# Another order for three kinds of attention heads and the projections beside them

**Profiler page.** One profiled execution on the slowest core, in us unless ns is written; L12 is line 12 of the kernel. 1 busy time (PEld: TensorE's weight loads), 2 busy tenths in 40 slices (PEclk: granted clock), 3 DMA queues, 4 the chain that ended last, 5 costly groups with the idle time before them and its releaser, 6 DMA issues. The chain is left out here.

```text
span 3188.3 us, 35115 instructions
## 1 busy us (share of the span) xinstructions
PE 3106.0 (97%) x14878; PEld 2482.6 (78%) x14878; DVE 1503.5 (47%) x2274; ACT 1016.5 (32%) x1500; POOL 317.8 (10%) x244
## 2 busy tenths in 40 slices
PE   9989999999999999999999999999999999999998
PEld 7656778877656787878888888878787876778887
DVE  3566333344565334343323224566767675543333
ACT  3363322233453223242121124343333323332222
POOL 1432100004423000000000001010101011000000
PEclk9989999999989999999999999999999999999999
DMA  5103433222105422221211112121212123222222
GB/s 186 53 19 141 160 142 117 92 85 86 40 29 192 152 100 84 93 107 57 77 53 67 60 60 100 53 83 57 83 57 83 57 83 136 93 86 100 93 99 73
DMA packets 44828, 285.75 MB, mean 90 GB/s; under 512 B 5135, under 2 KB 5151, under 8 KB 19200
## 3 DMA queue, kind: packets, MB, share of 16 engines
q1 hardware_dynamic: 42192, 269.76, 23.6%
q0 software_dynamic: 2480, 13.74, 1.2%
HBM read 277.17 MB, written 6.32 MB: 89 GB/s over the span
## 5 line engine op out<-in xcount | busy, mean ns | idle before, releaser
L720 PE MATMUL ps<-A1h,whi 128*128 128x512 f32 x2288 | 906.0, 396 | 29.1 <-DVE wlo L1535 12.6
L721 PE MATMUL ps<-A1l,whi 128*128 128x512 f32 x2288 | 894.0, 391 | 0.0
L722 PE MATMUL ps<-A1h,wlo 128*128 128x512 f32 x2288 | 893.8, 391 | 0.0
L1535 DVE TENSOR_TENSOR wlo<-wraw,whi 128x2048 fp32r<-128x2048 f32 (+2 forms) x216 | 454.3, 2103 | 261.8 <-ACT whi L1106 261.6
L720 PEld LDWEIGHTS ps<-A1h,whi 128*128 128x128 f32 x2288 | 431.8, 189 | 128.0 <-issue 18.3
L1106 ACT ACTIVATE whi<-wraw 128x2048 fp32r<-128x2048 f32 (+2 forms) x216 | 375.5, 1739 | 484.3 <-PE ps L722 482.2
L722 PEld LDWEIGHTS ps<-A1h,wlo 128*128 128x128 f32 x2288 | 431.1, 188 | 91.2
L721 PEld LDWEIGHTS ps<-A1l,whi 128*128 128x128 f32 x2288 | 431.7, 189 | 88.3 <-issue 2.2
L1714 DVE TENSOR_TENSOR SIL<-SIL,ps 128x512 f32<-128x512 f32 (+1 forms) x110 | 69.7, 634 | 586.5 <-PE ps L722 505.5
L1274 ACT ACTIVATE SIL<-ps 128x512 f32<-128x512 f32 (+1 forms) x110 | 61.0, 554 | 714.3 <-PE ps L722 714.3
L1896 DVE SCALAR_TENSOR_TENSOR CA<-YIN,vec,CA 128x512 f32<-128x512 f32 x240 | 180.2, 751 | 7.3
(11 more groups left out here) (376 smaller groups left out, 4437.0 us busy)
## 6 DMA issues: line engine op xcount, KB each, us to landing
wraw<-wstream SPq DMA_DIRECT2D x159, 1024.0 KB, 4.8
MW<-wstream SPq DMA_DIRECT2D x36, 1024.0 KB, 4.9
wraw<-wstream SPq DMA_DIRECT2D x42, 768.0 KB, 4.3
wraw<-wstream SPq DMA_DIRECT2D x34, 640.0 KB, 3.8
wraw<-wstream SPq DMA_DIRECT2D x4, 960.0 KB, 4.9
hk<-gd POOLq DMA_DIRECT2D x1, 2560.0 KB, 14.5
X<-xT SPq DMA_DIRECT2D x4, 512.0 KB, 7.1
sx<-X POOLq DMA_DIRECT2D x1, 2048.0 KB, 6.9
```

The lines of the kernel that those rows point to most:

```text
L720: mm(o, l[0], r[0], start=start, stop=False)
L721: mm(o, l[0], r[1], start=False, stop=False)
L722: return mm(o, l[1], r[0], start=False, stop=stop)
L1535: tt(wlo[i_ % 2][:, 0:n], wraw[i_ % 2][:, 0:n], raw(whi[i_ % 2][:, 0:n]), SUB).then_inc(ev("lo", i_).by(dve_wlo), 1)
```

**Old kernel.**

| | before |
|---|---|
| time, median of 3 | 3191.71 us (3191.62 to 3194.47) |
| the profiled execution: its time, its span | 3190.07 us, 3188.3 us |
| TensorE (PE) busy | 3106.0 us, 97% |
| VectorE (DVE) busy | 1503.5 us, 47% |
| ScalarE (ACT) busy | 1016.5 us, 32% |
| GpSimd (POOL) busy | 317.8 us, 10% |
| mean granted TensorE clock | 0.985 |

**Task.**

```python
proj = x @ w_in
# first kind (A), 6 heads of 64: columns 0:1152. Three windows with dilations, mixed by their
# log-sum-exps, which is one softmax over all keys with a table as bias and log of the count in it
oA = softmax(qA @ kA.T * 64**-0.5 + table_A) @ vA
# two-map kind (B), 4 heads: columns 1152:1920. Two causal softmax maps of 32 features, subtracted
oB = softmax(q1 @ k1.T * 32**-0.5 + bias) - lam * softmax(q2 @ k2.T * 32**-0.5 + bias)
oB = rms_norm(oB @ vB, subln_g) * (1 - lam_init)
# third kind (C), 6 heads: columns 1920:2336, latents cq (256), ckv (128) and kr (32)
q = rms_norm(cq, q_norm_g) @ w_uq        # 6 x (64 + 32 rotary)
kv = rms_norm(ckv, kv_norm_g) @ w_ukv    # 6 x (64 keys + 64 values)
oC = softmax(cat(q_n, rope(q_r)) @ cat(k_n, rope(kr)).T * 96**-0.5) @ vC   # causal
h = layer_norm(alpha * x + cat(oA, oB, oC) @ w_o)
x = layer_norm(alpha * h + (silu(h @ w_gate) * (h @ w_up)) @ w_down)
```

**Change tried.** The two-map heads come first, with the first kind's query, key and value projections beside them; then the first kind, with the key latent, the query latent and the third kind's up-projections beside it; then the third kind as before. Ahead of attention stand the two-map kind's projections (three panels) where the first kind's (five panels) stood. The panel of the keys' and values' up-projection is split in two. The first kind's values are summed in two halves, the first copied and the second added. The first kind's head outputs now go straight into the split form for the output projection, the two-map outputs through a buffer `HB`. The first kind's panels and those of the two-map kind are split by VectorE, `cq` by GpSimd. Buffers move to fit.

```diff
     for l in range(DEPTH):
+        t = cols(1152, 4)
+        for i in range(2):
+            panel(("qkB", l, i), "w_in", l, range(8), t[2 * i:2 * i + 2])
+        panel(("vB", l), "w_in", l, range(8), cols(1664, 2))
         t = cols(0, 6)
...
-    def projections():
+    def first_kind():
+        for n in range(3):
+            put("prep", "qkA", n)
+            for i in range(2):
+                yield from tile("qkA mm", n, i)
+                yield
+                put("qkA out", n, i)
+                yield
+        for i in range(2):
+            put("prep", "vA", i)
+            for s in range(4):
+                put("vA mm", i, s)
+                yield
+                put("vA out", i, s)
+                yield
+
+    def third_kind():
+        put("prep", "ckv")
+        yield from tile("ckv mm", 0)
+        yield
+        put("ckv out")
+        yield
+        for k, beside in enumerate((None, "latent", "latent mid", "latent out")):
+            put("ckv mm", 1, 2 * k, 2 * k + 2)
+            if beside:
+                put(beside, "kv")
+            yield
+        put("k turned")
         put("prep", "cq")
         for i in range(2):
-            yield from tile("cq mm", i)
-            yield
+            for k in range(0, 8, 2):
+                put("cq mm", i, k, k + 2)
+                if (i, k) == (0, 2):
+                    put("k rope")
+                yield
             put("cq out", i)
             yield
...
+        put("prep", "uk")
+        for hp in range(3):
+            put("kc mm", hp)
+            put(("latent", "latent mid", "latent out")[hp], "q")
             yield
+            put("kc out", hp)
             yield
...
         put("prep", "uq")
         for h in range(6):
             put("uq mm", h)
             yield
             put("uq out", h)
             yield
...
-                for k in range(5):
-                    while k > 2 and k - 3 not in heads_done:
+                for n, k in enumerate((3, 4, 0, 1, 2)):
+                    while k < 3 and k not in heads_done:
                         yield
...
-    kinds = {"A": (6, to_ha, projections(), 2.2), "B": (4, sub_norm, third_kind(), 1.65), "C": (6, to_heads, out_of_two(), 1.45)}
-    items = [(kd, h, i) for kd in "ABC" for p in range(0, kinds[kd][0], 2) for i in range(4) for h in (p, p + 1)]
+    kinds = {"B": (4, sub_norm, first_kind(), 3.0), "A": (6, to_ha, third_kind(), 2.0), "C": (6, to_heads, out_of_two(), 1.45)}
+    items = [(kd, h, i) for kd in "BAC" for p in range(0, kinds[kd][0], 2) for i in range(4) for h in (p, p + 1)]
...
-                   + [k for l in range(DEPTH) for k in [("ckv", l), ("qkB", l, 0), ("qkB", l, 1), ("vB", l), ("uq", l), ("ukv", l)]
+                   + [k for l in range(DEPTH) for k in [("ckv", l), ("cq", l), ("uk", l), ("uq", l), ("uv", l)]
...
             for l in range(DEPTH):
-                for n in range(3):
-                    two(panel("qkA", l, n), opIn[l], (0, 1), [("qkA", l, 2 * n), ("qkA", l, 2 * n + 1)])
+                for n in range(2):
+                    two(panel("qkB", l, n), opIn[l], (0, 1), [("qkB", l, n, 0), ("qkB", l, n, 1)])
                     if l == 0 and n == 0:
                         tables()
-                bs = [OB.take("vA", l, st) for st in range(4)]
-                for i in range(2):
-                    tokens(panel("vA", l, i), opIn[l], 4 * i, 4 * i + 4, bs)
+                tokens(panel("vB", l), opIn[l], 0, 8, [OB.take("vB", l, st) for st in range(4)])
                 if l == 0:
                     turn_tables()
```

More of the change, by code:

```diff
@@ L64, in weight_plan @@
             panel(("vA", l, i), "w_in", l, range(4 * i, 4 * i + 4), cols(768, 3))
-        panel(("cq", l), "w_in", l, range(8), cols(1920, 2))
         kr = list(range(2304, 2336))
         panel(("ckv", l), "w_in", l, range(8), cols(2176, 1) + [[-1] * 64 + kr + kr[16:] + kr[:16]])
-        t = cols(1152, 4)
-        for i in range(2):
-            panel(("qkB", l, i), "w_in", l, range(8), t[2 * i:2 * i + 2])
-        panel(("vB", l), "w_in", l, range(8), cols(1664, 2))
+        panel(("cq", l), "w_in", l, range(8), cols(1920, 2))
         uq = []
@@ L82, in weight_plan @@
             vn.append(list(range(128 * h + 64, 128 * h + 128)) + list(range(128 * h + 192, 128 * h + 256)))
-        panel(("ukv", l), "w_ukv", l, range(1), kn + vn)
+        panel(("uk", l), "w_ukv", l, range(1), kn)
+        panel(("uq", l), "w_uq", l, range(2), uq)
+        panel(("uv", l), "w_ukv", l, range(1), vn)
         for f, n in ((0, 3), (3, 3), (6, 2)):
@@ L241, in third_kind @@
             yield
[L242 to L247, removed]
+        put("prep", "uv")
         for s in range(4):
@@ L270, in to_ha @@
         put("ha out", c)
+        heads_done.add(c)
         yield
     def sub_norm(c):
-        for part in range(6):
+        for part in range(4):
             put("sub", c, part)
-            if part < 5:
+            if part < 3:
                 yield
-        heads_done.add(c)
     def to_heads(c):
@@ L537, in build @@
         VB = sb("VB", [128, 4, 256], T0 + 26)
-        QC = sb("QC", [96, 6, 512], T0)
-        KC = [sb("KCa", [96, 3, 512], T0 + 12), sb("KCb", [96, 3, 512], 80)]
-        VC = sb("VC", [128, 4, 384], 64)
+        QC = sb("QC", [96, 6, 512], T0 + 18)
+        KC = [sb(f"KC{h}", [96, 512], (74, 90)[h % 2] + h // 2 * 2) for h in range(6)]
+        VC = sb("VC", [128, 4, 384], T0 + 30)
         LQ = (sb("LQh", [128, 2, 512], T0 + 30, F32R), sb("LQl", [128, 2, 512], T0 + 34, F32R))
@@ L545, in build @@
         PT = sb("PT", [128, 2, 13, 128], T0 + 52)
[L546 to L549, removed]
+        HB, SBS, SBR = sb("HB", [128, 2, 512], T0 + 65), sb("SBS", [128, 512], T0 + 69), sb("SBR", [128, 512], T0 + 75)
+        LRK, LRQ = sb("LRK", [128, 512], T0 + 40), sb("LRQ", [128, 2, 512], T0 + 34)
         HID = (sb("HIDh", [128, 6, 512], T0, F32R), sb("HIDl", [128, 6, 512], T0 + 12, F32R))
@@ L582, in build @@
         PRs = Ring([Cell(PP[:, i, :]) for i in range(4)], uses, clock)
-        PR2 = Ring([Cell(sb(f"PQ{i}", [128, 512], kb)[:, :]) for i, kb in enumerate((74, 76, 78, 90))], uses, clock)
+        PR2 = Ring([Cell(sb(f"PQ{i}", [128, 512], kb)[:, :]) for i, kb in enumerate(T0 + 30 + 2 * i for i in range(4))], uses, clock)
         SILs = Ring([Cell(SIL[:, i, :]) for i in range(2)], uses, clock)
@@ L701, in build @@
         maps = {"A": 1, "B": 2, "C": 1}
-        pairs_of = [(kd, p) for kd, n in (("A", 3), ("B", 2), ("C", 3)) for p in range(n)]
+        pairs_of = [(kd, p) for kd, n in (("B", 2), ("A", 3), ("C", 3)) for p in range(n)]
         column = {}
@@ L817, in turn_tables @@
             def turn_tables():
-                for h in range(10):
+                for h in FLIPS:
                     b = PB.take("flip", h)
@@ L888, in attention @@
                         e.wait_ge(b.before, ev("sub sq", l, x[0]), ev("mats"))
-                        mm(b.ap, half, TA[:, 2, :], start=True, stop=True).then_inc(b.full.by(product), 1)
+                        mm(b.ap, half, SBS[:, :], start=True, stop=True).then_inc(b.full.by(product), 1)
                     elif what == "cq mm":
@@ L893, in attention @@
                         tile(("ckv", l), x[0], opIn[l], x[1], x[2], ("ckv", l, x[0]))
-                    elif what == "qkB mm":
-                        tile(("qkB", l, x[0]), x[1], opIn[l], x[2], x[3], ("qkB", l, x[0], x[1]))
+                    elif what == "qkA mm":
+                        tile(("qkA", l, x[0]), x[1], opIn[l], x[2], x[3], ("qkA", l, x[0], x[1]))
                     elif what == "latent" and x[0] == "q":
-                        sum_of(AB, ("lat", l, "q"), 512, [(TA[:, 2 * c, :], ev("lat sq", l, c), None) for c in range(2)])
+                        sum_of(AB, ("lat", l, "q"), 512, [(TA[:, 1 + c, :], ev("lat sq", l, c), None) for c in range(2)])
                     elif what == "latent":
                         sum_of(AB, ("lat", l, "kv"), 512, [(TA[:, 0, :], ev("lat sq", l, 2), None)])
[L900 to L910, removed]
+                    elif what == "vA mm":
+                        i, st = x
+                        p = panel("vA", l, i)
+                        b = AB.hold("vA", l, i, st)
+                        e.wait_ge(b.before)
+                        for k in range(4):
+                            last = mm3(b.ap[:, 0:384], opIn[l].at(4 * i + k, 128 * st, 128 * st + 128), p.block(k, 0, 3), k == 0, k == 3)
+                        last.then_inc(b.full.by(product), 1)
+                        used(p, b.full)
                     elif what == "uq mm":
@@ L1182, in attention @@
                             ACT.Copy, bias=0.0, scale=1.0).then_inc(b.free.by(act_out), 1)
[L1183 to L1190, removed]
+                    elif what in ("ha out", "oc out"):
+                        kd, c = ("A", x[0]) if what == "ha out" else ("C", 5 + x[0])
+                        b = ZB.of("o", l, kd, x[0])
```

(100 more changed lines are left out.)

111 lines of the change are left out of this document (43 added, 68 removed).

**After the run.** New time over old: 0.9962, so close to no change.

The changed kernel takes 3180.64 us (median of 5 runs, 3178.9 to 3181.3) against 3191.71 us before (5 runs, 3190.6 to 3194.5): 11.1 us less, a ratio of 0.9962 with a 95% interval of 0.9948 to 0.9977. The forecast was 38 us less.

The account below looks back on a forecast made before the run. TensorE, busy 97% of the span, was taken as the bound. About 45 us of idle and lost clock plus a few us of small gaps, less about a quarter, gave a 38 us gain: 3154 us, range 3136 to 3182.

Parts of the forecast that it names:

- the two-map stage: Layer one, 163 to 222 us: TensorE busy 49.39 of 59 us at mean clock 0.74, called the weak place; layer two repeats it.
- the weight splitting: VectorE takes on splitting the first kind's weights in the two-map stage, claimed to be then long enough for it.
- The start of the program: Claimed nearly neutral: hk table lands at 43.3 us, its turning matmuls start at about 44 us instead of 60.3.
- about 45 us in all: Recoverable on TensorE: 9.6 us idle plus 12.8 us clock in layer one, 8.9 plus 13.3 us in layer two.
- about a quarter: Deduction from the recoverable time; third-kind query chain beside the quicker first kind was said to hold up the softmax.
- few us of the small gaps: Small gaps around the two-map stages, claimed to give back a few us besides the about 45 us.
- the chain ScalarE, VectorE, GpSimd: Turned part of each third-kind query: ScalarE, VectorE, two GpSimd steps of 1.27 and 1.26 us; the next head waits.
- the third kind's small up-projections: In the old two-map stage, claimed to leave TensorE too thin, with idle time and low clock.
- The other side: First kind's stage falls into low clock and waits, VectorE overfills the new two-map stage: about 3205 us; slower given 0.05.

**Why the prediction was wrong.**

The change won 19 to 20 us and gave 7 to 8 of them back: moved beside the quicker first kind, the rotation of the third kind's queries (the "turn") became a ring over ScalarE and GpSimd that set the pace of the stage. With a second pair of buffers for it the changed kernel took 3172.5 us instead of 3180.6. The forecast, 38 us less, had counted too much as won and too little as lost.

**What was right.** I said that the two-map stage, where TensorE was busy 49 of 59 us at a clock of 0.74, would fill up beside the first kind's projections. It did: 70.00 of 70 us busy at 1.00 in layer one and 70.34 of 72 in layer two, about 15 and 13 us won. (All such losses are estimates: length of a stretch minus TensorE's busy time times its granted clock.) VectorE, with the weight splitting added, was busy 35.6 of 70 us and not overfull. The start of the program was neutral within half a us, as said; the table's turning matmuls start at 45.7 us, where I had estimated 44.

**The step that failed: how much comes back, "about 45 us in all", less "about a quarter".** By the estimate from the traces, the stretches that the 45 us were read from gave back 28.6, the "few us of the small gaps" about 5, as the 38 us need beside the 45, and the first kind's stage lost 23 us more than before, where the quarter allowed about 12. That makes 10.8 us, against 11.1 measured. Three things were behind the two wrong terms.

First, the window, 17 of the 45 us. I put all idle time and lost clock between 163 and 222 us (858 and 918 in layer two) on the two-map stage. The third kind's first scores stand at 206.3 and 898.9 us in that trace, so the last 16 us of each window are the third kind's start, where about 8.5 and 8.4 us are lost. The new order of the first two kinds hardly touches this: after the change it loses 6.9 and 7.4 us, and in layer one of the changed kernel with the query turn left out it still loses 7.3 us at a clock of 0.68. In these windows the two-map stages had 14.2 + 13.5 = 27.7 us to give, not 45; another 2.8 us lay ahead of them, since their first scores stand at 151 and 844 us.

Second, and this is what the change itself lost, the turn of the third kind's queries in its new place. I had named the chain ScalarE, VectorE, GpSimd, said that the next head waits for it and that it holds up the softmax, and let it cost "a quarter". The mechanism was right and the size was not. GpSimd's sum of one head let ScalarE copy the next, and that copy let GpSimd start; VectorE's product ran beside GpSimd's and was not in the ring. Moved beside the first kind, whose items are quick, the ring set the pace of the stage: one head in 4.05 us, with one item of the softmax per head, TensorE busy 16.55 of 24 us at 0.86 and about 9.8 us lost in those 24 us alone. A second pair of buffers, which takes only the wait of one head for the last out, brought the changed kernel from 3180.6 to 3172.5 us, and the same pair in the kernel before brought 0.3 us. With the turn left out the changed kernel took 3153.4 us (27.3 us less), the kernel before 3172.1 us (20.0 us less). So the new order made the turn dearer by 7 to 8 us, and without that it is worth 19 to 20 us: 3172.1 - 3153.4 = 18.8 us without the turn in both kernels, 3192.4 - 3172.5 = 19.9 us with the second pair of buffers in both. The gain of 11.1 us is that sum: 19 to 20 won, 8 given back to the ring.

Third, the rest of the turn. Its other 19 to 20 us were paid before and after alike, so they are no loss of the change, but they are the reason why the first kind's stage could not take over full: in layer one it lost 15.8 us after and 3.7 before. With the turn left out TensorE ran 173 to 192 us at full clock and lost 1.6 us. In the old place the turn cost as much: without it the two-map stage of the kernel before lost 7.8 us in layer one and not 15.4. So about half, in layer one, of what the prediction laid on "the third kind's small up-projections" there came with the turn of their results, and the change moved it along.

**The other side, as the prediction put it,** was that the first kind's stage would fall into low clock and waits as the two-map stage had, at about 3205 us. Half of it came: a clock of 0.86 and 0.80 in the stretches at its end, 0.81 in layer two, while VectorE did not overfill the two-map stage. Too little matmul work, the reason given, made the clock low but did not cost the time. With each query up-projection computed twice (72 matmuls more) the clock there was 1.00, and the time 3181.7 us, within the spread of the runs of 3180.6: the ring set the pace, and a faster clock between its waits won nothing.

The measured 3180.6 us lies just inside the stated range, which reached to 3182; that is its width and not its reasoning. Its low end, 3136 us, would have been a gain of 56 us, more than the sum had counted at all. The forecast of 3154 us is by chance the time of the changed kernel without the turn (3153.4). That is not a confirmation: that kernel does less work.

**What stays open.** The 19 to 20 us of the turn that do not hang on the buffers are 1.6 us for each of 12 heads. Per head the turn has 0.59 us more on ScalarE, 0.69 us on VectorE and 2.55 us on GpSimd. Letting VectorE's step start without ScalarE's copy, on top of the second pair of buffers, did not help (3174.4 us against 3172.5), so it is probably not that wait; that run also freed the product's bank later. GpSimd's work beside VectorE's, below, is a part that the trace shows and no run priced. Nor is it shown which part of the change wins the 19 to 20 us: the order, the rates at which the other work is handed out (3.0 and 2.0 pieces per item for 2.2 and 1.65), and the engines that split the panels changed together, and no run took them apart.

**What to carry to other kernels.**

Cut the windows of a profile where the stage changes, by the first instruction that reads the next stage's tiles, before counting what a stage could give back. Work that is moved beside quicker items brings its own latency: compare the ring's length per piece with the time per item of the new place, since here a ring of 4 us was free where the heads came 4.6 to 7 us apart, and set the pace where, with a second pair of buffers, they came 3.4 us apart. When such a ring turns up, try a second buffer before another order: here it gave 8.1 us in the stage where the ring set the pace, and 0.3 us, which is nothing clear of noise, where it did not.

**What the runs showed of the hardware.**

A GpSimd instruction holds up VectorE. The scaling of the probabilities by VectorE on 128 x 384 elements takes 0.40 us when GpSimd rests and up to 1.42 us when it works. VectorE's timeline of the changed kernel, with GpSimd's sums of the query turn at 180.97 to 182.22 and 185.01 to 186.27 us, and at 151.52 GpSimd idle:

```profile
151.52 0.40 DVE L1607 TENSOR_SCALAR PP<-PP,small 128x384 f32<-128x384 f32 x1
...
181.04 1.41 DVE L1607 TENSOR_SCALAR PP<-PP,small 128x384 f32<-128x384 f32 x1
185.06 1.42 DVE L1607 TENSOR_SCALAR PP<-PP,small 128x384 f32<-128x384 f32 x1
```

Both long ones start 0.05 to 0.07 us after a GpSimd sum and end about 0.2 us after it, and TensorE's transposes wait for exactly these two:

```profile
182.59 0.52 PE L870 MATMUL ps<-mats,PP 128*128 128x128 f32 x3 [1.84 <-DVE PP L1607]
...
186.63 0.52 PE L870 MATMUL ps<-mats,PP 128*128 128x128 f32 x3 [2.13 <-DVE PP L1607]
```

About 1.0 us of each wait is this (1.41 and 1.42 against 0.40). The other way round the trace shows less: a GpSimd sum that started at 176.87 us, 0.07 us behind a scaling of 0.33 us by VectorE, took 1.40 us instead of 1.25. The Trainium skill, page "SBUF — State Buffer", section "Who interferes with whom", says that VectorE in a two-port mode, which `tensor_scalar` can enter, and GpSimd take one shared pair of ports for a whole instruction, and that the later one is fully blocked. These rows agree: the long scaling ends about 0.2 us after GpSimd's sum does, so it mostly waited for that end and did not run beside it at a share of the speed. In which mode it ran the trace does not show.

Filling idle TensorE time with matmuls kept the granted clock at full speed: with each query up-projection computed twice it was 1.00 of 2.4 GHz from 180 to 200 us (90 matmuls, 17.12 us busy), against 0.78 with 48 matmuls and 13.67 us busy in the changed kernel, an average over time at 2.4 and at 1.2 GHz. The 72 matmuls cost nothing clear of noise (1.1 us), but the full clock brought nothing either, as the ring of the turn set the pace. The Trainium skill, page "TensorE: Matmul & The Clock Gate", Part 1, describes the low rate as the resting state that activity releases. These two stretches agree. Busy time alone does not tell the clock, as it grows when the clock is low: in the kernel before TensorE was busy 22.83 of 24 us at 0.64 (182 to 206 us).
